# Modulation of the prompt: half of the low parts and the weight slices' low parts on GpSimd, the join's loads issued by SyncE

## The chip, the cores and the metric

The kernel runs on one core of one Trainium2 chip. A core has TensorE (PE in the profile, with its weight loads as PEld), VectorE (DVE), ScalarE (ACT), GpSimd (POOL) and SyncE (SP), which here only starts DMAs; SP, POOL and ACT can each start DMAs. The metric is the device time of one execution in microseconds (us): 1983.2 us before the change, the median of three runs (1982.81 to 1983.4).

## The reference

One layer of a decoder for a prompt of 1024 tokens and for 8 samples with one new token each. Before the input projection each row of x is modulated by a conditioning vector:

```python
mod = (silu(c) @ w_ada + b_ada)[:, None, :]
sh_a, sc_a, g_a, sh_f, sc_f, g_f = jnp.split(mod, 6, axis=-1)
u = x * (1 + sc_a) + sh_a                      # 1024 x 1024 for the prompt
h, gb, gc, cq, ckv, kr = split(u @ w_in)       # 3 x 512 conv columns, then 384 + 256 + 32 = 672
```

The three conv pieces feed a short gated convolution; the last 672 columns feed a latent attention. The samples attend to 8192 cached tokens each, read through a page table. Both outputs go through one output projection, a layer norm, a gated feed-forward layer and a second layer norm.

## The kernel before

The kernel is a row of stages, each a block with one instruction list for each engine, and a barrier of all engines between two stages. In order: the modulation vectors and the samples' projection; the decode attention over the caches (it ends near 365 us); the stage of this change, `phase_modulate_x` (367 to 413 us); `phase_low_rank`, the projection on the 672 columns (from 413 us); the conv columns; the prompt's attention; the output projection with the first layer norm; the feed-forward layer with the second.

Every matmul operand is kept as two fp32r numbers: a high part, which is the value rounded to fp32r as it is written, and a low part, which is the value minus the high part. `phase_modulate_x` makes both parts of u, turned so that the model dimension lies on the partitions (tile `U`: [128, high or low, 8, 1032]), and both parts of the 672 columns of w_in (`w_nat`, which lies in the tiles `mix_conv` for the high and `mix_attn` for the low parts).

The work is cut into 32 units (g, k): g is one of four groups of 256 tokens, k one of 8 blocks of 128 model columns. For a unit
- TensorE turns two 128x128 pieces of `x_nat` into one PSUM bank of four (L756); it waits until DVE has read the bank's last contents (`u_32`);
- ACT scales and shifts the bank, which writes the high part into `U` (L763);
- DVE computes the same again in full fp32 from PSUM into `u32` (L781), and subtracts the high part from it (L785): the low part. The L785 instruction has two inputs in SBUF.

After every fourth unit ACT copies one slice of w_in (128x672, L768), and DVE computes its low part (L789), again with two inputs in SBUF. There are 8 slices, numbered kk.

SP starts the loads, in the order of its list. For group g it waits for `turned >= 8*(g-1)` (the group whose half of `x_nat` is overwritten has been turned), loads 1 MB of x (L735), and then the slices k = 2g and 2g+1 (L740), each of which waits until slice k-2 has its low part (`wn_lo`), since `w_raw` has two halves. So x of group 2 comes in SP's list behind slice 3, which waits for the low part of slice 1, made after unit 7.

The instruction lists hold no loop over time: an engine runs its list strictly in order, and only semaphores join the lists.

Meanwhile POOL, with nothing else to do in this stage, starts the 24 small loads of `DecodeJoin.fetch`: 8 of `o_rows` (64.5 KB each, from DRAM), and 8 pairs of `lat_rows` (8 KB) and `s_rows` (32 bytes) within SBUF. They gather the decode attention's partial results by (sample, head); `weigh` in the next stage is the first to read them.

Of the kernel before, what the change touches and what calls it, by code (L numbers as in the profile page):

```python
# [13 lines left out]
F32 = mybir.dt.float32  # L14
# [3 lines left out]
ALU = mybir.AluOpType  # L18
# [3 lines left out]
P = 128  # L22
D = 1024
KD = D // P
SEQ = 1024
NS = 8
# [19 lines left out]
class Order:  # L46
# [10 lines left out]
    def wait(self):  # L57
        self.eng.wait_ge(self.sem, self.base + self.n)
# [11 lines left out]
class Core:  # L70
# [13 lines left out]
    def sem(self, name):  # L84

        self.stage_sems.append(self.nc.alloc_semaphore(name=name))
        return self.stage_sems[-1]
# [620 lines left out]
def phase_modulate_x(core, io, M):  # L708

    nc = core.nc  # L710
    ps, ident, modT, U = core.ps, core.ident, core.modT, M["U"]
    sem = core.sem
    with ExitStack() as scope:
        def sb(name, shape, dt=F32):
            return scope.enter_context(nc.sbuf_tensor(name, shape, dt))

        x_nat = sb("x_nat", [P, 2, 2, D])
        x_s = x_nat[0:NS, 1, 1]
        u32 = sb("u32", [P, 2, 256])
        u_s = sb("u_s2", [P, KD, NS])  # L720
        w_raw = sb("wn_raw", [P, 2, NAT])
        x_in, xs_in, wn_in = [sem("xa_in0"), sem("xa_in1")], sem("xs2_in"), [sem("wn_in0"), sem("wn_in1")]
        turned, u_hi, u_32, u_lo, wn_hi, wn_lo = (sem(n) for n in ("xa_turned", "u_hi", "u_32", "u_lo", "wn_hi", "wn_lo"))
        us_turned, us_order = sem("us_turned"), sem("us_order")
        x_d = io["x_prompt"][0].rearrange("(g a p) n -> g p a n", p=P, a=2)
        w_d = io["w_in"][0].rearrange("(k p) n -> k p n", p=P)
        units = [(g, k) for g in range(4) for k in range(KD)]
        with nc.Block() as block:
            @block.sync
            def _(sp):  # L730
                for g in range(4):
                    wait(sp, turned, 8 * (g - 1))
                    if g == 1:
                        sp.wait_ge(us_turned, 1)
                    sp.dma_start(x_nat[:, g % 2], x_d[g]).then_inc(x_in[g % 2], 16)  # L735
                    if g == 0:
                        sp.dma_start(x_s, io["x_sample"].rearrange("b s d -> (b s) d")).then_inc(xs_in, 16)
                    for k in (2 * g, 2 * g + 1):
                        wait(sp, wn_lo, k - 1)
                        sp.dma_start(w_raw[:, k % 2], w_d[k][:, 3 * CONV:]).then_inc(wn_in[k % 2], 16)  # L740

            @block.gpsimd
            def _(pool):
                M["join"].fetch(pool, io)

            @block.tensor
            def _(pe):
                pe.wait_ge(xs_in, 16)
                for k in range(KD):
                    last = pe.transpose(ps[:, 4, k * NS:(k + 1) * NS], x_s[:, k * P:(k + 1) * P], ident[0:NS, 0:NS])  # L750
                last.then_inc(us_turned, 1)
                for n, (g, k) in enumerate(units):
                    pe.wait_ge(x_in[g % 2], 16 * (g // 2 + 1))
                    wait(pe, u_32, n - 3)
                    for a in range(2):
                        last = pe.transpose(ps[:, n % 4, a * P:(a + 1) * P], x_nat[:, g % 2, a, k * P:(k + 1) * P], ident[:])  # L756
                    last.then_inc(turned, 1)

            @block.scalar
            def _(act):  # L760
                for n, (g, k) in enumerate(units):
                    act.wait_ge(turned, n + 1)
                    act.activation(U[:, 0, k, g * 256:(g + 1) * 256], ps[:, n % 4, 0:256], ACT.Identity,  # L763
                                   bias=modT[:, k, NS:NS + 1], scale=modT[:, KD + k, NS:NS + 1]).then_inc(u_hi, 1)
                    if n % 4 == 3:
                        kk = n // 4
                        act.wait_ge(wn_in[kk % 2], 16 * (kk // 2 + 1))
                        act.activation(M["w_nat"][0][:, kk], w_raw[:, kk % 2], ACT.Copy).then_inc(wn_hi, 1)  # L768

            @block.vector  # L770
            def _(dve):
                order = Order(dve, us_order)
                dve.wait_ge(us_turned, 1)
                order.then(dve.tensor_tensor(u_s[:], ps[:, 4, 0:64].rearrange("p (k s) -> p k s", s=NS),
                                             modT[:, KD:2 * KD, 0:NS], ALU.mult))
                order.then(dve.tensor_tensor(u_s[:], u_s[:], modT[:, 0:KD, 0:NS], ALU.add))
                order.then(dve.tensor_copy(U[:, 0, :, SEQ:], u_s[:]))
                order.then(dve.tensor_tensor(U[:, 1, :, SEQ:], u_s[:], U[:, 0, :, SEQ:].bitcast(F32), ALU.subtract))
                for n, (g, k) in enumerate(units):
                    dve.wait_ge(u_hi, n + 1)  # L780
                    dve.tensor_scalar(u32[:, n % 2], ps[:, n % 4, 0:256], modT[:, KD + k, NS:NS + 1], modT[:, k, NS:NS + 1],  # L781
                                      ALU.mult, ALU.add).then_inc(u_32, 1)
                    dve.wait_ge(u_32, n + 1)
                    at = U[:, :, k, g * 256:(g + 1) * 256]
                    dve.tensor_tensor(at[:, 1], u32[:, n % 2], at[:, 0].bitcast(F32), ALU.subtract).then_inc(u_lo, 1)  # L785
                    if n % 4 == 3:
                        kk = n // 4
                        dve.wait_ge(wn_hi, kk + 1)
                        dve.tensor_tensor(M["w_nat"][1][:, kk], w_raw[:, kk % 2], M["w_nat"][0][:, kk].bitcast(F32),  # L789
                                          ALU.subtract).then_inc(wn_lo, 1)  # L790


def phase_low_rank(core, io, M):
# [1304 lines left out]
def prompt(core, io, new_token):  # L2098
# [11 lines left out]
    with ExitStack() as scope:  # L2110
        def sb(name, shape, dt=F32):
            return scope.enter_context(nc.sbuf_tensor(name, shape, dt))

        M["cqT"], M["latT"] = sb("cqT_hl", [P, 2, KQ, SEQ], F32R), sb("latT_hl", [P, 2, KV, SEQ], F32R)
        with ExitStack() as inner:
            M["U"] = inner.enter_context(nc.sbuf_tensor("U", [P, 2, KD, TT], F32R))
            M["stateT"] = inner.enter_context(nc.sbuf_tensor("stateT", [P, KC, NS, 2], F32))
            M["convT"] = inner.enter_context(nc.sbuf_tensor("convT", [P, KC, 3], F32))
            with ExitStack() as join_scope:
                M["join"] = DecodeJoin(core, join_scope, new_token)  # L2120
                phase_modulate_x(core, io, M)
                core.end_stage()
                phase_low_rank(core, io, M)
                core.end_stage()
            phase_conv(core, io, M)
            core.end_stage()
        phase_prompt_attention(core, io, M)
        core.end_stage()
# [43 lines left out]
```

## Time and profile before

| | |
|---|---|
| median of the runs | 1983.2 us (1982.81 to 1983.4, 3 runs) |
| the profiled execution | 1985.05 us, of which the span from first to last instruction 1983.0 us |
| PE busy | 1693.2 us, 85% |
| DVE busy | 918.8 us, 46% |
| ACT busy | 492.5 us, 25% |
| POOL busy | 214.2 us, 11% |

The span is what the trace covers; all times in the rows are microseconds from its start. "Busy" is the time an engine works on instructions. In a stretch of the timeline each row has a start, a length, the engine, the line of the kernel, the operation and its tiles, and in brackets how long the engine had been idle before it and what ended that idleness. "SPq" rows are DMAs being started by SP: the length is the time that the start costs SP, not the transfer. "x2" says that neighbouring rows of one kind were merged, and then the length runs from the first start to the last end.

### The profile page before, as it was taken

The numbers are of one execution on the slowest core, as the hardware profiler recorded it, in microseconds if no ns is written. First come the engines' busy times: TensorE is split into PE (matmuls) and PEld (weight loads), VectorE is DVE, ScalarE is ACT, GpSimd is POOL, SyncE is SP. The second block draws the span as 40 slices with busy tenths as digits, with TensorE's granted clock in tenths as the row PEclk, the third lists the DMA queues.
The fourth block names the chain that finished last, engine by engine and source line by source line (L and its number), as shares of the span: only waits on it lengthen the run. The fifth ranks groups of instructions, "written<-read, shape, count | busy, mean of one in ns | idle before, by whom it ended". The sixth has DMA issues, their size and how long they took to land. (4 is left out here: it accounts for less than half of the span.)

```text
span 1983.0 us, 28362 instructions
## 1 busy us (share of the span) xinstructions
PE 1693.2 (85%) x11276; PEld 1454.1 (73%) x11276; DVE 918.8 (46%) x1624; ACT 492.5 (25%) x969; POOL 214.2 (11%) x183
## 2 busy tenths in 40 slices
PE   7966888578998788887879649999999999999981
PEld 2223444368998667666679649999999999999981
DVE  1138888454334545455434853344333424333337
ACT  0102222322111344443433331111211121112123
POOL 0023442200000202102002320000000000000006
PEclk9988989679999697878889869999999999999995
DMA  9639998420211000000041131211121122112013
GB/s 346 213 132 379 367 358 346 116 67 20 63 43 34 20 8 7 14 0 0 0 139 64 55 117 33 64 32 51 45 63 32 32 63 62 33 32 63 1 59 134
DMA packets 121212, 183.71 MB, mean 93 GB/s; under 512 B 17414, under 2 KB 86926, under 8 KB 112940
## 3 DMA queue, kind: packets, MB, share of 16 engines
q1 hardware_dynamic: 106876, 101.98, 16.4%
q0 software_dynamic: 12480, 76.11, 10.0%
q10 hardware_dynamic: 1776, 4.51, 0.6%
q8 instruction: 56, 0.92, 0.2%
q14 instruction: 24, 0.20, 0.0%
HBM read 172.31 MB, written 10.21 MB: 92 GB/s over the span
## 5 line engine op out<-in xcount | busy, mean ns | idle before, releaser
L1943 PE MATMUL ps<-mix_conv,wf_hl 128*128 128x384 f32 (+1 forms) x1584 | 272.6, 321 | 11.4 <-DVE wf_hl L1968 11.4
L1943 PE MATMUL ps<-mix_attn,wf_hl 128*128 128x384 f32 (+1 forms) x1584 | 271.0, 320 | 0.0
L1943 PEld LDWEIGHTS ps<-mix_conv,wf_hl 128*128 128x128 f32 x1584 | 255.3, 189 | 11.5 <-DVE wf_hl L1968 11.5
L1943 PEld LDWEIGHTS ps<-mix_attn,wf_hl 128*128 128x128 f32 x1584 | 253.7, 188 | 0.0
L1957 PE MATMUL ps<-hid,wd_hl 128*128 128x384 f32 (+1 forms) x1584 | 249.9, 319 | 0.0
L1957 PEld LDWEIGHTS ps<-hid,wd_hl 128*128 128x128 f32 x1584 | 248.8, 188 | 0.0
L1983 DVE TENSOR_TENSOR h<-ps,gate 128x384 f32<-128x384 f32 (+1 forms) x66 | 34.0, 515 | 321.7 <-PE ps L1943 321.7
L1998 DVE TENSOR_TENSOR acc<-ps,acc 128x384 f32<-128x384 f32 (+1 forms) x240 | 123.7, 515 | 93.5 <-PE ps L1957 93.5
L572 DVE STREAM_TRANSPOSE lat_T<-lat_raw 128x2048 f32<-128x2048 f32 x64 | 146.7, 2295 | 35.9 <-DMA lat_raw<-in_cache_latent,idx_l 35.7
L1014 PE MATMUL ps<-U,wc_hl 128*128 128x384 f32 (+1 forms) x864 | 138.4, 323 | 8.6 <-DVE wc_hl L1028 8.6
L1014 PEld LDWEIGHTS ps<-U,wc_hl 128*128 128x128 f32 x864 | 138.2, 191 | 8.9 <-DVE wc_hl L1028 8.9
L1612 POOL TENSOR_TENSOR ln_y<-ln_y,ln_g 128x1024 f32<-128x1024 f32 (+3 forms) x18 | 38.1, 2119 | 966.0 <-ACT ln_y L1602 965.9
L1923 ACT ACTIVATE hid<-h 128x384 fp32r<-128x384 f32 (+1 forms) x66 | 32.4, 490 | 258.1 <-DVE h L1983 258.1
L231 PE MATMUL ps<-w_ada_sb,cT 128*9 128x512 f32 x192 | 88.8, 618 | 1.5 <-DMA w_ada_sb<-in_w_ada 1.5
L1364 PE MATMUL ps<-QT,KT 97*128 97x512 f32 (+3 forms) x288 | 80.8, 396 | 5.8 <-ACT QT L1259 5.8
L468 PE MATMUL ps<-lat_T,q_block 128*32 128x256 f32 x1024 | 62.5, 399 | 21.8 <-DVE lat_T L572 21.8
L1377 PE MATMUL ps<-PT,V 128*65 128x512 f32 (+3 forms) x288 | 67.9, 352 | 14.5 <-ACT o_raw L1266 14.5
L1470 DVE TENSOR_REDUCE top<-ps 128x1 f32<-128x128 f32 (+3 forms) x64 | 48.1, 756 | 66.7 <-PE ps L1340 65.5
L454 POOL DMA_INDIRECT lat_raw<-in_cache_latent,idx_l x64 | 64.1, 1002 | 109.8 <-PE ps L480 100.4
L1475 DVE TENSOR_TENSOR PT<-prob,PT 128x512 fp32r<-128x512 f32 (+1 forms) x96 | 52.6, 554 | 50.3 <-ACT PT L1253 50.1
L1913 ACT ACTIVATE wd_hl<-wd_raw 128x1024 fp32r<-128x1024 f32 x22 | 23.2, 1055 | 197.0 <-PE ps L1957 197.0
L480 PE MATMUL ps<-lat_raw,p_T 128*8 128x256 f32 x1024 | 70.2, 409 | 1.6 <-ACT p_T L551 1.6
(312 smaller groups left out, 2280.9 us busy)
## 6 DMA issues: line engine op xcount, KB each, us to landing
w_ada_sb<-in_w_ada SPq DMA_DIRECT2D x12, 2048.0 KB, 8.4
wf_raw<-in_w_gate SPq DMA_DIRECT2D x22, 512.0 KB, 4.0
wf_raw<-in_w_up SPq DMA_DIRECT2D x22, 512.0 KB, 5.3
wd_raw<-in_w_down SPq DMA_DIRECT2D x22, 512.0 KB
wc_raw<-in_w_in SPq DMA_DIRECT2D x24, 256.0 KB, 3.2
x_nat<-in_x_prompt SPq DMA_DIRECT2D x4, 1024.0 KB, 7.5
wo_raw<-in_w_o SPq DMA_DIRECT2D x8, 512.0 KB, 4.1
ln_x<-in_x_prompt SPq DMA_DIRECT2D x8, 512.0 KB, 4.3
```

Of the source, the lines that this page charges most:

```text
L231: last = pe.matmul(ps[0:NS + 1, 1 + n % 2, :], cT[:, k, :], w_ada_sb[:, n % 3, k, :], start=k == 0, stop=k == KD - 1)
L454: pool.indirect_dma_start(raw[:, r].rearrange("p i d -> p (i d)"), None, lat_rows_d, bass.IndirectOffsetOnAxis(ap=idx_l[:, n // 8, g:g + 1 ...
L468: last = pe.matmul(ps[32 * j:32 * j + 32, PSC[u % 2], 0:256].rearrange("p (i t) -> p i t", t=32), qblk[:, u // 2, c, :], x, start=c == 0, ...
L480: last = pe.matmul(ps[32 * a:32 * a + H, PO[u % 2], 0:KVR], pT[:, u % 2, i, j, :], raw[:, n % RAW, i, :], start=j == 0 and i < 4, stop=j = ...
L572: dve.transpose(latT[:, n % TSL].rearrange("p i c t -> p (i c t)"), raw[:, n % RAW].rearrange("p i d -> p (i d)")).then_inc(lat_turned, 1)
L1014: last = pe.matmul(ps[:, u % 6, 0:tn], w, x, start=j == 0, stop=j == 3 * KD - 1)
L1364: last = pe.matmul(ps[:, 4 + n % 2, q0:], k, q, start=j == 0, stop=j == 2 and not diagonal)
L1377: last = pe.matmul(ps[0:VD + 1, 6, q0:], v, p, start=kb == 0 and j == 0, stop=n in LAST and j == 2)
L1475: dve.tensor_tensor(PT[:, n % NPT, 1, q0:], prob[:, n % NPR, q0:], PT[:, n % NPT, 0, q0:].bitcast(F32), ALU.subtract).then_inc(pt_lo, 1)
L1943: last = pe.matmul(ps[:, 2 * (q % 2) + g, 0:tn], a, x, start=j == 0, stop=j == 3 * KD - 1)
L1957: last = pe.matmul(ps[:, 4 + q % 4, 0:tn], a, x, start=j == 0, stop=j == 5)
L1998: dve.tensor_tensor(at, ps[:, 4 + q % 4, 0:tn], at, ALU.add).then_inc(added, 1)
```

## The change

In `phase_modulate_x`
- the low part of each odd unit (n % 2 == 1) is computed by POOL, not by DVE; the even units stay on DVE;
- the low parts of all 8 slices are computed by POOL, behind the odd unit that they follow;
- `u32` gets four buffers in place of two. DVE waits before unit n (odd, from 5 on) until POOL has read unit n-4;
- the 24 loads of the join are started by SP, behind the slices of group 1 and ahead of x of group 2.

DVE still computes the full fp32 value of every unit. In the changed file the lines stand a few further down (L735 has become L736, L740 L741, L781 L795, L785 L800; the new POOL lines are L751 and L755).

```diff
--- before.py
+++ after.py
@@ -716,15 +716,16 @@
 
         x_nat = sb("x_nat", [P, 2, 2, D])
         x_s = x_nat[0:NS, 1, 1]
-        u32 = sb("u32", [P, 2, 256])
+        u32 = sb("u32", [P, 4, 256])
         u_s = sb("u_s2", [P, KD, NS])
         w_raw = sb("wn_raw", [P, 2, NAT])
         x_in, xs_in, wn_in = [sem("xa_in0"), sem("xa_in1")], sem("xs2_in"), [sem("wn_in0"), sem("wn_in1")]
         turned, u_hi, u_32, u_lo, wn_hi, wn_lo = (sem(n) for n in ("xa_turned", "u_hi", "u_32", "u_lo", "wn_hi", "wn_lo"))
-        us_turned, us_order = sem("us_turned"), sem("us_order")
+        us_turned, us_order, u_lo_pool = sem("us_turned"), sem("us_order"), sem("u_lo_pool")
         x_d = io["x_prompt"][0].rearrange("(g a p) n -> g p a n", p=P, a=2)
         w_d = io["w_in"][0].rearrange("(k p) n -> k p n", p=P)
         units = [(g, k) for g in range(4) for k in range(KD)]
+        odd = lambda n: (n + 1) // 2
         with nc.Block() as block:
             @block.sync
             def _(sp):
@@ -738,10 +739,21 @@
                     for k in (2 * g, 2 * g + 1):
                         wait(sp, wn_lo, k - 1)
                         sp.dma_start(w_raw[:, k % 2], w_d[k][:, 3 * CONV:]).then_inc(wn_in[k % 2], 16)
+                    if g == 1:
+                        M["join"].fetch(sp, io)
 
             @block.gpsimd
             def _(pool):
-                M["join"].fetch(pool, io)
+                for n, (g, k) in enumerate(units):
+                    if n % 2:
+                        pool.wait_ge(u_32, n + 1)
+                        at = U[:, :, k, g * 256:(g + 1) * 256]
+                        pool.tensor_tensor(at[:, 1], u32[:, n % 4], at[:, 0].bitcast(F32), ALU.subtract).then_inc(u_lo_pool, 1)
+                    if n % 4 == 3:
+                        kk = n // 4
+                        pool.wait_ge(wn_hi, kk + 1)
+                        pool.tensor_tensor(M["w_nat"][1][:, kk], w_raw[:, kk % 2], M["w_nat"][0][:, kk].bitcast(F32),
+                                           ALU.subtract).then_inc(wn_lo, 1)
 
             @block.tensor
             def _(pe):
@@ -778,16 +790,14 @@
                 order.then(dve.tensor_tensor(U[:, 1, :, SEQ:], u_s[:], U[:, 0, :, SEQ:].bitcast(F32), ALU.subtract))
                 for n, (g, k) in enumerate(units):
                     dve.wait_ge(u_hi, n + 1)
-                    dve.tensor_scalar(u32[:, n % 2], ps[:, n % 4, 0:256], modT[:, KD + k, NS:NS + 1], modT[:, k, NS:NS + 1],
+                    if n % 2 and n >= 4:
+                        dve.wait_ge(u_lo_pool, odd(n - 4))
+                    dve.tensor_scalar(u32[:, n % 4], ps[:, n % 4, 0:256], modT[:, KD + k, NS:NS + 1], modT[:, k, NS:NS + 1],
                                       ALU.mult, ALU.add).then_inc(u_32, 1)
-                    dve.wait_ge(u_32, n + 1)
-                    at = U[:, :, k, g * 256:(g + 1) * 256]
-                    dve.tensor_tensor(at[:, 1], u32[:, n % 2], at[:, 0].bitcast(F32), ALU.subtract).then_inc(u_lo, 1)
-                    if n % 4 == 3:
-                        kk = n // 4
-                        dve.wait_ge(wn_hi, kk + 1)
-                        dve.tensor_tensor(M["w_nat"][1][:, kk], w_raw[:, kk % 2], M["w_nat"][0][:, kk].bitcast(F32),
-                                          ALU.subtract).then_inc(wn_lo, 1)
+                    if n % 2 == 0:
+                        dve.wait_ge(u_32, n + 1)
+                        at = U[:, :, k, g * 256:(g + 1) * 256]
+                        dve.tensor_tensor(at[:, 1], u32[:, n % 4], at[:, 0].bitcast(F32), ALU.subtract).then_inc(u_lo, 1)
 
 
 def phase_low_rank(core, io, M):
```

How the lists read. SP in this stage before, from x of group 0 (`x_nat` is x, `wn_raw` the slices of w_in):

```order
L735 DMA x_nat<-in_x_prompt 128x2x1024
L737 DMA x_nat<-in_x_sample 8x1024
L740 DMA wn_raw<-in_w_in 128x672 x2
L735 DMA x_nat<-in_x_prompt 128x2x1024
L740 DMA wn_raw<-in_w_in 128x672 x2
L735 DMA x_nat<-in_x_prompt 128x2x1024
L740 DMA wn_raw<-in_w_in 128x672 x2
```

The same list after the change, from x of group 1 to x of group 2; the pair L648, L649 stands eight times, and one time is shown:

```order
L736 DMA x_nat<-in_x_prompt 128x2x1024
L741 DMA wn_raw<-in_w_in 128x672 x2
L645 DMA o_rows<-o_scratch 8x8x258 x8
L648 DMA lat_rows<-lat_s 8x256
L649 DMA s_rows<-s_new 8x1
...
L736 DMA x_nat<-in_x_prompt 128x2x1024
L741 DMA wn_raw<-in_w_in 128x672 x2
```

Twenty-four DMA starts now stand between slice 3 and x of group 2.

DVE before, two units and the slice that follows them (units 2 and 3, slice 0, unit 4):

```order
L781 TENSOR_SCALAR u<-ps,modT 128x256
L785 TENSOR_TENSOR U<-u,U 128x256
L781 TENSOR_SCALAR u<-ps,modT 128x256
L785 TENSOR_TENSOR U<-u,U 128x256
L789 TENSOR_TENSOR mix_attn<-wn_raw,mix_conv 128x672
L781 TENSOR_SCALAR u<-ps,modT 128x256
```

DVE after the change, units 0 to 4 (`x2` are an odd unit and the even one behind it):

```order
L795 TENSOR_SCALAR u<-ps,modT 128x256
L800 TENSOR_TENSOR U<-u,U 128x256
L795 TENSOR_SCALAR u<-ps,modT 128x256 x2
L800 TENSOR_TENSOR U<-u,U 128x256
L795 TENSOR_SCALAR u<-ps,modT 128x256 x2
```

POOL after the change, from the start of the stage (before, the 24 DMA starts of `fetch` stood here):

```order
L745 UNCONDITIONAL_BRANCH
L751 ISA
L751 TENSOR_TENSOR U<-u,U 128x256 x2
L755 TENSOR_TENSOR mix_attn<-wn_raw,mix_conv 128x672
L751 TENSOR_TENSOR U<-u,U 128x256 x2
```

For four units DVE had nine instructions and has six; POOL has three.

## Rows read from the trace of the kernel before

**Rows 1.** Busy time by engine, from the first unit to the last (373 to 412.47).
```profile
core 0: us, PE busy (x) PEld busy (x) DVE busy (x) ACT busy (x) POOL busy (x), PEclk, DMA share, GB/s
373.00:412.47 39.47, 19.87 (x72) 11.53 (x72) 35.34 (x76) 21.79 (x40) 7.74 (x15) 0.50 0.59 155
```
**Rows 2.** Waits from 373 to 413: engine, line, waited for, us in total, times, longest.
```profile
PE ps L756 <- DMA x_nat<-in_x_prompt: 9.2, 3, 4.6
```
**Rows 3.** Timeline, DVE: first unit, four units with their slice, the last slice.
```profile
375.84 0.54 DVE L781 TENSOR_SCALAR u<-ps,modT 128x256 f32<-128x256 f32 x1 [0.32 <-ACT U L763]
...
402.77 0.85 DVE L789 TENSOR_TENSOR mix_attn<-wn_raw,mix_conv 128x672 fp32r<-128x672 f32 x1
403.54 0.54 DVE L781 TENSOR_SCALAR u<-ps,modT 128x256 f32<-128x256 f32 x1
404.11 0.42 DVE L785 TENSOR_TENSOR U<-u,U 128x256 fp32r<-128x256 f32 x1
...
407.20 0.85 DVE L789 TENSOR_TENSOR mix_attn<-wn_raw,mix_conv 128x672 fp32r<-128x672 f32 x1
...
411.62 0.85 DVE L789 TENSOR_TENSOR mix_attn<-wn_raw,mix_conv 128x672 fp32r<-128x672 f32 x1
```
**Rows 4.** Timeline, SP's DMA starts in this stage.
```profile
367.21 0.40 SPq L735 DMA_DIRECT2D x_nat<-in_x_prompt  x1
...
380.38 4.75 SPq L740 DMA_DIRECT2D wn_raw<-in_w_in  x2
385.18 0.43 SPq L735 DMA_DIRECT2D x_nat<-in_x_prompt  x1
...
395.18 0.43 SPq L735 DMA_DIRECT2D x_nat<-in_x_prompt  x1
```
**Rows 5.** Timeline, the beginning of groups 0, 2 and 3.
```profile
374.44 2.75 PE L756 MATMUL ps<-ident,x_nat 128*128 128x128 f32 x10
...
392.95 1.97 PE L756 MATMUL ps<-ident,x_nat 128*128 128x128 f32 x8 [3.02 <-DMA x_nat<-in_x_prompt]
...
394.69 0.54 DVE L781 TENSOR_SCALAR u<-ps,modT 128x256 f32<-128x256 f32 x1
...
400.36 1.11 PE L756 MATMUL ps<-ident,x_nat 128*128 128x128 f32 x4 [1.58 <-DMA x_nat<-in_x_prompt]
```
**Rows 6.** Timeline, POOL's DMA starts for the join, first kinds.
```profile
367.78 4.59 POOL L645 DMA_DIRECT2D o_rows<-o_scratch  x8 [33.99 <-POOLq L96]
372.36 0.55 POOL L648 DMA_DIRECT2D lat_rows<-lat_s  x1
```
**Rows 7.** Line L735, the four loads of x.
```profile
DMA to landing us min/median/max: 5.1/7.5/9.9
```
**Rows 8.** POOL's two-input instructions elsewhere: count, busy us, mean ns of one.
```profile
L1199 POOL TENSOR_TENSOR rot<-rot 32x512 f32<-32x512 f32 x16 | 20.5, 1279 | 242.2 <-DVE rot L1454 242.2
L1612 POOL TENSOR_TENSOR ln_y<-ln_y,ln_g 128x1024 f32<-128x1024 f32 x8 | 19.1, 2384 | 172.2 <-ACT ln_y L1602 172.0
L1612 POOL TENSOR_TENSOR ln_y<-ln_y,ln_g 128x768 f32<-128x768 f32 x8 | 14.6, 1831 | 791.0 <-ACT ln_y L1602 791.0
```
**Rows 9.** Timeline of the last layer norm, POOL and DVE.
```profile
1937.27 1.81 POOL L1614 TENSOR_TENSOR ln_y<-ln_y,ln_b 128x768 f32<-128x768 f32 x1
1939.04 1.98 POOL L1612 TENSOR_TENSOR ln_y<-ln_y,ln_g 128x768 f32<-128x768 f32 x1
...
1937.44 1.92 DVE L1612 TENSOR_TENSOR ln_y<-ln_y,ln_g 128x256 f32<-128x256 f32 x1
...
1944.78 0.41 DVE L1612 TENSOR_TENSOR ln_y<-ln_y,ln_g 128x256 f32<-128x256 f32 x1
```
**Rows 10.** Timeline, SP's starts of small transfers elsewhere, 4 and 6 of them.
```profile
363.79 1.28 SPq L606 DMA_DIRECT2D o_scratch<-o_sb  x4
652.27 3.61 SPq L1179 DMA_DIRECT2D uq_raw<-in_w_uq  x6
```
**Rows 11.** Timeline, the next stage: its first matmul, and the first read of the join's rows.
```profile
418.65 0.69 PE L873 MATMUL ps<-mix_conv,U 128*128 128x384 f32 x1
...
418.98 0.15 DVE L656 COPY m_all<-o_rows 64x2 f32<-64x2 f32 x1
```

## The prediction, as it was written before the changed kernel ran

> **What bounds the kernel now.** I read the busy times by engine first. Over the whole span TensorE is busy 85% of the time, but an average over stages says nothing of this one, so I cut out the stretch of the change with the view of windows. There DVE is busy 35.34 of 39.47 us, TensorE 19.87, ACT 21.79, and POOL only with 7.74 us of DMA starts [rows 1]. The timeline of DVE shows a fixed rhythm: from one slice (L789) to the next 4.43 us, and in it nothing idle [rows 3]. Eight such sets of four units are 35.4 us; DVE's first unit starts at 375.84 and its last slice ends at 411.62 + 0.85 = 412.47, which is 36.6 us. So DVE bounds the stage, and the other 1.2 us are a wait for x of group 1. The barrier behind it lets everything that follows begin, so a microsecond here is a microsecond of the kernel.
>
> The second thing to see is how close the next bound lies. The waits show TensorE idle 9.2 us, three times, for a load of x [rows 2]. That idleness is hidden today only since DVE is some units behind. SP starts x of group 2 at 385.18, TensorE first reads it at 392.95, and DVE takes its first unit at 394.69; x of group 3 is started at 395.18 and read at 400.36 [rows 4, 5]. Whoever delays the start at 385.18 by more than the 1.7 us between 392.95 and 394.69 (less the 1.4 us that a unit takes from TensorE to DVE, seen at 374.44 and 375.84 [rows 3, 5]) delays DVE. There is 0.3 us of slack, and no more.
>
> **The start of the stage.** POOL's 24 DMA starts at 367.78 and on [rows 6] go, and with them small transfers that ran beside the first loads. x of group 0 is started at 367.21 [rows 4]. The loads of x took 5.1 to 9.9 us to land [rows 7]; an undisturbed one takes 5.1, lands at 372.3, with the samples' rows and their eight small transposes ahead of the first unit 1.4 us later, 373.7 in place of 374.44. I take 0.8 us earlier (bounds 0 and 0.8). DVE then starts at 375.0, and x of group 1 lands in time: the idle 1.2 us go too.
>
> **The rhythm.** DVE loses the L785 of two units in four (0.42 us each) and L789 (0.85); what stays is 4 x 0.54 + 2 x 0.42 = 3.0 us [rows 3]. POOL gets two 128x256 and one 128x672 subtraction for each set. The trace has no such sizes on POOL, but three others: 1279 ns for 512 columns, 1831 for 768, 2384 for 1024 [rows 8]. They lie on a line, 2.16 ns a column and 172 ns besides, which gives 0.73 us for 256 columns and 1.62 us for 672. I allow 0.08 us between two of them (an estimate: the two POOL rows at 1937.27 and 1939.04 stand with nothing between them [rows 9], so it may be less), and a set costs POOL 2 x 0.73 + 1.62 + 3 x 0.08 = 3.31 us. So POOL, not DVE, sets the rhythm: 3.31 in place of 4.43. The bounds: in proportion to the 768 columns, without a fixed part, 0.61 and 1.60, a set of 3.06; and at most the next larger row of each, 1.28 and 1.83, a set of 4.63, no better than before. I take the line, as three rows lie on it.
>
> **DVE and POOL at once.** In the last layer norm a DVE instruction with two SBUF inputs, 128x256, took 1.92 us when it began 0.17 us behind a POOL instruction, and ended 0.28 us after that one's end; the same instruction alone took 0.41 us. The POOL instruction behind it took 1.98 us in place of 1.81 [rows 9]. So the two are done one after the other. Both of DVE's remaining L785 in a set are such instructions; L781 reads PSUM and is not. POOL works nearly all the time, so most of the L785 wait for a POOL instruction, and POOL then waits up to 0.28 us for DVE. I take 0.2 us for each of the two L785 of a set as POOL's loss: 3.7 us a set (bounds 3.31, and the 4.5 of a rival below).
> The Trainium skill (SBUF — State Buffer, Who interferes with whom) has it as a rule: a DVE instruction with two SBUF inputs and a GpSimd instruction that reads SBUF exclude each other for the whole instruction. The rows agree. Without the rule the sum below would be 1.5 us less.
>
> **SP's list.** This is the term that decides. SP reaches the 24 starts of the join when slice 3 is started, and that waits for the low part of slice 1. With DVE at 375.0, unit 3's value is there after 3.0 + 0.3 us of lock, 378.3; POOL's unit 3 ends at 379.1, slice 0 at 380.8, slice 1 one set later, 384.3 (384.78 before, where SP could start slice 3; the end of the row at 380.38 is that start [rows 4]). The start of slice 3 costs 0.4 us: 384.7. Then 24 starts. SP's starts of small transfers stand 0.32 us apart (1.28 us for four), and 0.60 us apart where there are three dimensions on 128 partitions (3.61 us for six) [rows 10]; x itself costs 0.43 [rows 4]. I take 0.45 for the 8 of o_rows, which have three dimensions, and 0.34 for the 16 others: 3.6 + 5.5 = 9.1 us. The bounds are 24 x 0.32 = 7.7, and 24 x 0.60 = 14.4.
> So x of group 2 is started at 393.8, not at 385.18. All that is queued behind the 24 starts is late: slices 4 and 5, x of group 3, slices 6 and 7. Meanwhile TensorE, ACT, DVE and POOL finish group 1 by about 390 and stand still. x of group 2 lands 5.1 (like group 3) to 7.7 us later (like group 2; 392.95 - 385.18); I take 6.4: 400.2. DVE's unit 16 starts 1.4 us later, 401.6. x of group 3, some 1.3 us of starts behind, is there before unit 24 is due.
> The Trainium skill (DMA: Bandwidth & Descriptors, Issuing engines are not separate DMA queues) says that issuing from several engines saves only the time to initiate, "which is usually small relative to the DMA itself". Here the rows speak against it: 24 starts at 0.32 us or more outweigh the 5.1 to 7.7 us of the load that stands behind them. By the page this term would be small; that is rival A.
>
> **To the end of the stage.** From unit 16, POOL's first instruction can start after 0.54 + 0.42 + 0.54 = 1.5 us, then four sets: 1.5 + 4 x 3.7 = 16.3 less 0.2 for the last, 16.1: the stage ends at 417.7, against 412.47.
>
> **The sum.** 417.7 - 412.47 = +5.2 us. In parts: the start -0.8, the 16 later units 1.7 us less (17.8 us from 394.69 to 412.47, now 16.1), DVE's start of them 401.6 - 394.69 = +6.9; the start's gain is already in that last term, so the sum is +6.9 - 1.7 = +5.2. Behind the barrier nothing changes: the join's rows are first read at 418.98, 0.3 us behind the stage's first matmul [rows 11], and were started 20 us before. The profiled execution took 1985.05 us, and would take 1990.3; it stands 1.85 us above the median of 1983.2, so I forecast 1983.2 + 5.2 = 1988.4 us.
>
> **Rivals.**
> A. The starts cost SP next to nothing, and the split works: faster. Place: the start of x of group 2, which would be at 385; landed at 391.4, unit 16 at 392.8, the end 16.1 us later, 408.9: -3.6 us; with the early landing of 5.1 us and the rhythm of 3.31 it is 385.0 + 5.1 + 1.4 + 14.7 = 406.2, which is -6.3, 1976.9. It decides where the 24 starts take under 9.1 - 5.2 = 3.9 us, 0.16 us each. For it: the engines other than DVE have 18 us free [rows 1]. Against it: the shortest spacing that SP shows is twice that [rows 10]. Chance 7%.
> B. The lock costs more: where a slice on POOL (1.62 us) covers a L785, DVE's next values come late and POOL idles behind them; a set costs DVE 3.0 + 1.3 + 0.2 = 4.5. Four sets at 4.5 in place of 3.7: +3.2, and slice 1 later by 0.8: 1992.4. For it: the row of 1.92 us. Against it: POOL has queued work while DVE waits. Chance 11%.
> C. The 24 transfers, spread over few partitions, still occupy the queue when x of group 2 enters it, and it lands as late as group 1 did beside POOL's, 9.9 us: +3.5, 1991.9. Chance 10%.
> D. POOL's instructions cost their upper bounds; a set of 4.63: slice 1 at 386.6, the end at about 423.6: 1994. Chance 5%.
> E. Cheap starts, an early landing and no loss to the lock together cancel the delay: 384.7 + 7.7 + 5.1 + 1.4 + 14.7 = 413.6, +1.1: 1984.3. This is the low end of my forecast; beyond it lies a remainder of 5% with no difference at all.
>
> **How the numbers follow.** My forecast, +1 to +9 us, has 62%. What a measurement can tell from no change is about 0.2%, 4.0 us, so I split it at 1987.2, a little below its middle: 36 slower, 26 the same. A is 5 faster and 2 the same; B, C and D are 26 slower; the remainder of 5 the same. Together: faster 5%, the same 33%, slower 62%. The range takes the lower bounds (-0.7, with 3.06 a set) and the upper ones of the starts and the landing (+5.3 and +1.3 on the sum): 1982.5 to 1995.5.
>
> **What would show it.** Right: SP's 24 starts stand between 384.5 and 394, x of group 2 behind them; TensorE idles some 10 us for it in one piece, where before it was 3.0; slices on POOL take 1.6 us, and single L800 take over 1 us. If x of group 2 is started before 389, I am wrong on the starts; if the stage ends at 417 to 418 with POOL busy all along instead of idle at 390 to 401, I am right by accident. A first POOL instruction far above 0.73 us would point to code that is fetched late, which I price at nothing since POOL is free from 367 to 377.

## The result, and the profile after

The changed kernel took 1988.72 us (median of 20 runs), the kernel before 1984.03 us on the same chips: the ratio is 1.0024, with a 95% interval from 1.0016 to 1.0032, or 3.2 to 6.3 us. It is slower, by 4.8 us where 5.2 were forecast (1988.4). Ratios leave out disturbed runs; the only one among all kernels was a run of e8 below, at 5746.7 us.

The profiled execution took 1989.14 us, with a span of 1987.3. Its stage starts 2.85 us earlier than the one before (364.36 against 367.21), as the decode attention ended earlier; over all the kernels below this start lies anywhere from 363.2 to 374.4, so it says nothing of the change. From here all times of the stage are counted from SP's first start of x. From there to the last low part it takes 51.55 us (415.91 - 364.36), and took 45.26. To the first matmul of the next stage it takes 57.84 us, and took 51.44: +6.4 us. What follows took 1564.3 us before and 1565.1 after, so the difference lies in this stage.

The timeline of SP's DMA starts, which answers to [rows 4]; the columns are start, length, queue, line, tiles:

```profile
364.36 0.40 SPq L736 DMA_DIRECT2D x_nat<-in_x_prompt  x1
...
377.98 3.63 SPq L741 DMA_DIRECT2D wn_raw<-in_w_in  x2
381.65 2.77 SPq L645 DMA_DIRECT2D o_rows<-o_scratch  x8
384.46 0.73 SPq L648 DMA_DIRECT2D lat_rows<-lat_s  x1
385.24 0.58 SPq L649 DMA_DIRECT2D s_rows<-s_new  x1
...
393.75 0.56 SPq L649 DMA_DIRECT2D s_rows<-s_new  x1
394.36 0.45 SPq L736 DMA_DIRECT2D x_nat<-in_x_prompt  x1
```

The 24 starts fill SP from 381.65 to 394.3 without a gap, 12.7 us, and x of group 2 is the next start. It stood 17.97 us into the stage before and stands at 30.00 now.

The timeline of TensorE at the beginning of group 2, and of DVE, POOL and the next stage's first matmul, which answers to [rows 3, 5, 11]:

```profile
399.33 2.67 PE L768 MATMUL ps<-ident,x_nat 128*128 128x128 f32 x10 [16.53 <-DMA x_nat<-in_x_prompt]
...
386.11 0.53 DVE L795 TENSOR_SCALAR u<-ps,modT 128x256 f32<-128x256 f32 x1
400.65 0.54 DVE L795 TENSOR_SCALAR u<-ps,modT 128x256 f32<-128x256 f32 x1 [14.01 <-ACT U L775]
...
404.42 1.80 POOL L755 TENSOR_TENSOR mix_attn<-wn_raw,mix_conv 128x672 fp32r<-128x672 f32 x1
406.18 1.59 POOL L751 TENSOR_TENSOR U<-u,U 128x256 fp32r<-128x256 f32 x2
407.73 1.79 POOL L755 TENSOR_TENSOR mix_attn<-wn_raw,mix_conv 128x672 fp32r<-128x672 f32 x1
...
414.32 1.59 POOL L755 TENSOR_TENSOR mix_attn<-wn_raw,mix_conv 128x672 fp32r<-128x672 f32 x1
...
422.20 0.69 PE L883 MATMUL ps<-mix_conv,U 128*128 128x384 f32 x1
```

TensorE waits 16.5 us in one piece for x of group 2, and through it DVE stands still for 14.0 us, where the wait for this load was 3.0 us of TensorE's time and none of DVE's [rows 5]. When data is there, the rhythm on POOL is 3.31 us for four units (404.42 to 407.73), against 4.43 on DVE [rows 3].

The windows view of the stretch from the first unit to the last, which answers to [rows 1]:

```profile
370.15:415.91 45.76, 18.77 (x72) 10.88 (x72) 27.17 (x52) 20.94 (x40) 25.54 (x24) 0.50 0.40 132
```

DVE is busy 27.2 us, not 35.3, and POOL 25.5 us, where the 7.7 before were DMA starts. No engine is busy for more than 60% of the stretch: nothing that computes bounds it any longer.

The source view of L736, the four loads of x from start to landing, which answers to [rows 7]:

```profile
DMA to landing us min/median/max: 5.2/6.4/7.7
```

### The profile page after: what moved, and what is told of

Its sections match the earlier page's. It is cut to its first block and busy times, and to the rows that moved or that the text cites. A ratio compares the mean times of both kernels' runs of the same rounds, so it can differ in the third digit from the quotient of the medians.

```text
span 1987.3 us, 28376 instructions
## 1 busy us (share of the span) xinstructions
PE 1688.9 (85%) x11276; PEld 1452.8 (73%) x11276; DVE 911.1 (46%) x1600; ACT 491.1 (25%) x969; POOL 226.8 (11%) x183
## 5 line engine op out<-in xcount | busy, mean ns | idle before, releaser
L1953 PE MATMUL ps<-mix_conv,wf_hl 128*128 128x384 f32 (+1 forms) x1584 | 272.7, 321 | 11.1 <-DVE wf_hl L1978 11.1
L468 PE MATMUL ps<-lat_T,q_block 128*32 128x256 f32 x1024 | 66.5, 418 | 22.6 <-DVE lat_T L572 22.6
L1485 DVE TENSOR_TENSOR PT<-prob,PT 128x512 fp32r<-128x512 f32 (+1 forms) x96 | 52.6, 554 | 50.3 <-ACT PT L1263 50.1
L468 PEld LDWEIGHTS ps<-lat_T,q_block 128*32 128x32 f32 x1024 | 33.9, 121 | 51.3 <-issue 34.6
```

Of the source, the lines that this page charges most:

```text
L468: last = pe.matmul(ps[32 * j:32 * j + 32, PSC[u % 2], 0:256].rearrange("p (i t) -> p i t", t=32), qblk[:, u // 2, c, :], x, start=c == 0, ...
L1485: dve.tensor_tensor(PT[:, n % NPT, 1, q0:], prob[:, n % NPR, q0:], PT[:, n % NPT, 0, q0:].bitcast(F32), ALU.subtract).then_inc(pt_lo, 1)
L1953: last = pe.matmul(ps[:, 2 * (q % 2) + g, 0:tn], a, x, start=j == 0, stop=j == 3 * KD - 1)
```

## The experiments

Two theories stood against each other. Theory S: SP's 24 starts hold x of group 2, and the division of work by itself gains. Rival L: DVE and POOL exclude each other, which eats the gain, and the starts cost little. The column "stage" runs from SP's first start of x to the last low part, "to matmul" to the first matmul of the next stage, both from the trace; the ratio is that of the runs to the kernel before.

| kernel | stage | to matmul | ratio (95% interval) |
|---|---|---|---|
| before | 45.3 | 51.4 | |
| the change | 51.6 | 57.8 | 1.0024 (1.0016 to 1.0032) |
| starts on SP, old division (e1) | 54.4 | 62.0 | 1.0048 (1.0035 to 1.0061) |
| new division, starts on POOL (e2) | 43.9 | 53.1 | 1.0010 (0.9997 to 1.0022) |
| starts spread over SP's waits (e3) | 43.8 | 50.8 | 0.9999 (0.9988 to 1.0010) |
| starts behind x of group 2 (e5) | 49.0 | 56.4 | 1.0032 (1.0021 to 1.0042) |
| even units' values in PSUM (e6) | 50.3 | 57.3 | 1.0031 (1.0022 to 1.0039) |
| x first, starts spread (e8) | 42.3 | 49.4 | 0.9992 (0.9979 to 1.0005) |
| e8 with the values in PSUM (e9) | 41.5 | 49.0 | 0.9972 (0.9960 to 0.9984) |
| e8 with slice 2 ahead of x (e10) | 40.8 | 47.8 | 0.9981 (0.9971 to 0.9991) |
| e10 with the values in PSUM (e11) | 40.7 | 47.7 | 0.9972 (0.9959 to 0.9985) |

The column "to matmul" and the ratios agree within some 2 us but for e9, whose runs are 3 us better than its trace. Each kernel has one trace, and its ratio is to the kernel before on the same chip. In most of the variants some 0.8 us of what the stage gains is gone again by the first matmul: from the last low part to it 6.2 us pass before, and 7.0 to 7.1 in e3, e6, e8, e10 and e11. No run tells why.

**e1: the starts alone.** The kernel before, and on SP

```diff
+                    if g == 1:
+                        M["join"].fetch(sp, io)
```

with the call on POOL removed.

> Half of the change alone: DVE computes all low parts as before, and the 24 starts of the join stand on SP behind slice 3. Stage length is counted from SP's first start of x to the last low part: 45.3 us before, 51.6 with the whole change. Theory S (the 24 starts, 12.7 us on SP, hold x of group 2): x of group 2 starts 12.7 us later, DVE's unit 16 some 9 us later, and with DVE's old rhythm of 4.43 nothing comes back: stage 54 to 55, the kernel 9 us slower (ratio 1.0045). Rival L (the loss of the change lies in DVE and POOL excluding each other, the starts are hidden): stage 45 to 48, ratio under 1.0015.

The waits of this kernel (who waited for whom, us in total, times, longest):

```profile
PE ps L754 <- DMA x_nat<-in_x_prompt: 14.2, 1, 14.2
DVE u L779 <- ACT U L761: 11.0, 2, 10.6
```

Stage 54.4 us, ratio 1.0048. x of group 2 starts 30.2 us into the stage, not 18.0. This half costs 9.1 us of stage by itself, in one wait for x of group 2, with POOL computing nothing. That is theory S.

**e2: the division alone.** The changed kernel, with

```diff
-                    if g == 1:
-                        M["join"].fetch(sp, io)
...
             def _(pool):
+                M["join"].fetch(pool, io)
```

> The other half alone: POOL takes the low parts as in the change, but starts the join's loads first, as before. Theory S: POOL is free some 13 us after the stage's start, about 4 us after its first low part is due; then eight sets of 3.31 us: stage 40 to 44, the kernel 1 to 5 us faster than before (ratio 0.9975 to 0.9995). Rival L: no faster than before, ratio 1.000 or above.

The stage is 1.4 us shorter than before, as theory S has it, but the time is not: 1.0010, which is rival L's number. The timeline at the end of the stage shows most of the reason.

```profile
412.61 1.59 POOL L754 TENSOR_TENSOR mix_attn<-wn_raw,mix_conv 128x672 fp32r<-128x672 f32 x1
417.00 0.33 SPq L837 DMA_DIRECT2D gq<-in_g_q  x1
```

From the last low part to SP's first start of the next stage 2.8 us pass, where it was 0.8 us in the kernel before (412.47 to 413.25) and 0.8 in the changed kernel (415.91 to 416.72). Another 1.0 us goes between that start and the first matmul (6.4 us, where it was 5.4). Of the profiled kernels only this one both starts the join's DMAs on POOL and computes there. What takes the 2.0 us at the barrier is open; no run tells it.

**e3: the starts where SP waits.**

```diff
+                parts = M["join"].fetch_parts(sp, io)          # the same 24 starts, one by one
+                some = lambda n: [next(parts) for _ in range(n)]
...
                     sp.dma_start(x_nat[:, g % 2], x_d[g]).then_inc(x_in[g % 2], 16)
+                    some((0, 10, 4, 2)[g])
...
-                    if g == 1:
-                        M["join"].fetch(sp, io)
+                    if g == 0:
+                        some(8)
```

> The whole change, but the 24 starts are put where SP waits: 8 behind the slices of group 0, 10 behind x of group 1, 4 behind x of group 2, 2 behind x of group 3. Theory S: x of group 2 starts some 17.4 us into the stage (30.0 with the change), DVE's unit 16 starts near 25, then 15.3 us as measured: stage 39 to 42, the kernel 4 to 6 us faster than before (ratio 0.997 to 0.998). Rival L: the rhythm, not SP, sets the time: stage 45 or more, ratio 1.000 or above.

The same work by the same engines, in another order of one list: x of group 2 starts 17.1 us into the stage, as expected, and the stage is 7.8 us shorter than with the change; the ratio is 0.9999. The loss is gone, but so is the gain: the stage is 43.8 us, not 39 to 42, and the ratio is not the 0.997 to 0.998 of theory S. The waits say what is left:

```profile
PE ps L779 <- DMA x_nat<-in_x_prompt: 10.5, 3, 5.9
```

Three waits for x, of 5.9, 0.3 and 4.3 us: x of group 1 now lands 11.1 us after its start, with o_rows started ahead of it (5.3 us in e5, where nothing of the join stands ahead of it), and x of group 3 starts only behind the low part of slice 3.

**e5: the starts behind x of group 2.**

```diff
                     sp.dma_start(x_nat[:, g % 2], x_d[g]).then_inc(x_in[g % 2], 16)
+                    if g == 2:
+                        M["join"].fetch(sp, io)
```

> The whole change, but the 24 starts stand directly behind x of group 2 rather than ahead of it, in one piece. Theory S: x of group 2 is on time and x of group 3 is late: it starts near 17.8 + 12.7 + 1 = 31.5 us, lands near 37, unit 24 at 38.4 in place of 31.6; two sets and 1.5 us later the end: stage 45 to 47, ratio 0.9995 to 1.001: half of the loss of the change is gone, not all. Rival L: no different from the change, ratio 1.002 to 1.003.

x of group 2 starts at 17.3 us and x of group 3 at 31.8, as expected. But the stage was 49.0, not 45 to 47, and the runs, 1.0032, cannot tell it from the change (here theory S missed and the rival's number held). The waits for loads say what I had left out:

```profile
PE ps L768 <- DMA x_nat<-in_x_prompt: 14.3, 3, 9.4
ACT mix_conv L780 <- DMA wn_raw<-in_w_in: 9.8, 3, 8.1
```

TensorE waits 9.4 us for group 3 and also 4.8 for group 2: that load is seen even when it is started on time. But DVE's longest stop between two units, 7.7 us, is neither. ACT waits 8.1 us for slice 4, which stands behind the 24 starts as well (started 30.9 us into the stage), and all units of group 2 behind unit 19 wait with it. Whatever SP starts late has a reader, not only x. The trace's 4.9 us to the next matmul lie in the interval of 4.2 to 8.3 us.

**e6: what the exclusion costs.** DVE keeps an even unit's value in PSUM, and its subtraction then has one input in SBUF:

```diff
-                    dve.tensor_scalar(u32[:, n % 4], ps[:, n % 4, 0:256], ...
+                    full = u32[:, n % 4] if n % 2 else ps[:, 5 + n % 4 // 2, 0:256]
+                    dve.tensor_scalar(full, ps[:, n % 4, 0:256], ...
```

> The change as it is, but the full value of an even unit goes to PSUM, not to SBUF, so that DVE's subtraction has only one input in SBUF. Theory S with the lock as I priced it (DVE and POOL exclude each other, but POOL's own work sets the rhythm): L800 takes about 0.42 us every time (0.43 to 1.83 now), POOL's slices 1.60 in place of 1.79, the rhythm falls from 3.31 to about 3.1, and the stage, which still waits for x of group 2, by 1 us: 50.5; ratio 1.0015 to 1.003, hardly to be told from the change. Rival L (the lock costs the change its gain): the stage falls by 4 us or more, ratio under 1.001.

The instructions of this stage by line, of the changed kernel and then of e6 (count, busy us, mean ns):

```profile
L755 POOL TENSOR_TENSOR mix_attn<-wn_raw,mix_conv 128x672 fp32r<-128x672 f32 x8 | 13.8, 1719 | 0.0
L751 POOL TENSOR_TENSOR U<-u,U 128x256 fp32r<-128x256 f32 x16 | 12.3, 783 | 59.5 <-DVE u L795 59.5
L800 DVE TENSOR_TENSOR U<-u,U 128x256 fp32r<-128x256 f32 x16 | 11.4, 714 | 0.6
```

```profile
L755 POOL TENSOR_TENSOR mix_attn<-wn_raw,mix_conv 128x672 fp32r<-128x672 f32 x8 | 12.8, 1605 | 0.0
L751 POOL TENSOR_TENSOR U<-u,U 128x256 fp32r<-128x256 f32 x16 | 11.5, 728 | 59.3 <-DVE u L796 59.3
L801 DVE TENSOR_TENSOR U<-ps,U 128x256 fp32r<-128x256 f32 x16 | 6.8, 424 | 0.5
```

DVE's subtraction takes 424 ns every time, not 714 on the mean, and all POOL instructions lose their excess. The rhythm falls to 2.93 us, from one slice on POOL to the next:

```profile
406.87 1.60 POOL L755 TENSOR_TENSOR mix_attn<-wn_raw,mix_conv 128x672 fp32r<-128x672 f32 x1
...
409.80 1.61 POOL L755 TENSOR_TENSOR mix_attn<-wn_raw,mix_conv 128x672 fp32r<-128x672 f32 x1
```

So the exclusion cost 0.38 us a set. The stage gained 1.3 us; the runs, 1.0031, do not tell it from the change. Rival L is out.

**e8 and e9: x ahead of the slices.** The start of x of group 2 goes ahead of slices 2 and 3, x of group 3 between slices 4 and 5, and the 24 starts behind x of group 1 (14), slice 3 (4), slice 5 (4) and slice 6 (2). e9 adds the edit of e6.

> The change with another order of SP's list and nothing else: x of a group stands ahead of the slice that it followed (x2 ahead of slices 2 and 3, x3 between slices 4 and 5), and the 24 starts are spread over SP's waits behind x of group 1 (14, then 4, 4 and 2). With the starts spread alone the stage took 43.8 us, and TensorE waited 6.0 us for x of group 1 (o_rows ahead of it), and 4.3 for x of group 3 (started only after the low part of slice 3). Theory S (a load of x takes 5 to 6 us, and is seen whenever SP reaches it less than that ahead of its group): each x is there in time, POOL sets the rhythm throughout: 8.0 + 1.5 + 8 x 3.31 = 36 us, ratio 0.995 to 0.997. Rival L: the rhythm is not kept once the engines never stand still, and the stage stays above 41 us.

> The last kernel together with the even units' values in PSUM. Theory S with the lock: with no wait for a load left, what POOL loses to DVE's two-input instructions is now on the path: rhythm 3.1 in place of 3.31, stage 34.5 in place of 36, 1.5 us shorter; ratio 0.994 to 0.997, not to be told from the last kernel by the runs, but by the trace. Rival (the lock costs nothing where POOL sets the rhythm): the same stage length within 0.3 us.

The waits of e8 for loads:

```profile
ACT mix_conv L806 <- DMA wn_raw<-in_w_in: 8.4, 4, 6.2
...
PE ps L794 <- DMA x_nat<-in_x_prompt: 0.6, 1, 0.6
```

TensorE's waits are gone and another has come: ACT waits 6.2 us for slice 2, and since ACT's list is in order, the units behind it wait too. I took the cause to be that the slice is queued behind 1 MB of x, which the next two kernels test. The stage was 42.3 us, not 36, and the runs show no difference from before. e9 was 0.9 us shorter in the trace (1.5 expected), at 41.5 us and not 34.5; its runs are faster than before, 0.9972, by some 0.3%.

**e10 and e11: slice 2 ahead of x of group 2 again.**

```diff
-                some(14)
+                some(12)
+                load_w(2)
                 load_x(2)
-                load_w(2)
                 load_w(3)
```

> As the kernel with x first and the starts spread, but slice 2 goes back ahead of x of group 2 (12 starts, slice 2, x2, slice 3, then as there). That kernel took 42.3 us: ACT waited 6.2 us for slice 2, which was queued behind 1 MB of x. Theory S (what is missing is only the order of two loads): ACT no longer waits for slice 2, x2 starts near 14 us and lands near 20, and the stage takes 37 to 38.5 us; ratio 0.995 to 0.998. Rival: the wait moves to x of group 2 or 3 and the stage stays above 41.

> The same with the even units' full values in PSUM. The rhythm was 2.93 us in place of 3.31 in the two runs that have it. Theory S: stage 35.5 to 37.5 us, and the fastest of all: ratio 0.994 to 0.997. Rival (with a rhythm under 3 us the loads of x, some 5.5 us each and started only when the group before last is turned, are the bound): the stage is not shorter than in e10 by more than 0.5 us.

The waits of e10 for loads:

```profile
ACT mix_conv L806 <- DMA wn_raw<-in_w_in: 6.5, 4, 3.3
...
PE ps L794 <- DMA x_nat<-in_x_prompt: 3.5, 2, 3.1
```

Stages of 40.8 and 40.7 us: better, and 2 to 3 us above what I expected. Ten us of waiting for loads are left in e10, in pieces of up to 3.3. The order of the two loads is not the whole cause. In e11, with the same list of SP, slice 2 again stands ahead of x of group 2, and yet:

```profile
ACT mix_conv L806 <- DMA wn_raw<-in_w_in: 8.4, 4, 5.5
```

From its start to ACT's read slice 2 took 7.0 and 7.4 us behind x (e8, e9), and 5.4 and 7.5 us ahead of it (e10, e11), where in the changed kernel, with no load of the join started shortly before, it took 3.0. The windows of e11 while ACT waits, and of the changed kernel while x of group 2 is under way:

```profile
378.00:382.00 4.00, 2.63 (x9) 1.15 (x8) 2.31 (x6) 0.89 (x2) 3.19 (x4) 0.50 1.10 159
396.00:400.00 4.00, 0.67 (x3) 0.67 (x4) 0.00 (x0) 0.00 (x0) 0.00 (x0) 0.50 0.96 380
```

The last two numbers are the busy share of the DMA engines and GB/s. They are busy throughout in both, and move 159 GB/s (285 in the same stretch of e10) where they move 380 for the load of x alone. In e3, while x of group 1 is late, it is 171 (371 to 381), and in the kernel before, where that load took 9.9 us beside POOL's transfers, 207 (375 to 384). In all of these o_rows (8 x 64.5 KB) had been started a few us earlier. So the transfers of the join, and not only their starts, look to be what slows the loads here; no run leaves o_rows out, so that is not shown. Even without them, the two buffers of a set of slices are tight: at the rhythm of 3.31 us four slices of the changed kernel each held ACT for 0.7 to 1.0 us. More buffers were not tried. e11 gains nothing over e10 in the trace, which is its rival's number. e9, e10 and e11 are all ahead of both kernels (0.9972, 0.9981, 0.9972); their intervals overlap, so the runs do not put them in order.

**e4 and e12: what a start costs.** The changed kernel with `lat_rows` loaded from DRAM, and in e12 also into neighbouring partitions:

```diff
-            pool.dma_start(self.lat_rows[h::H, :], self.lat_s[:])
+            pool.dma_start(self.lat_rows[h::H, :], io["new_latent_sample"].rearrange("l b s r -> (l b s) r"))      # e4
+            pool.dma_start(self.lat_rows[h * H:(h + 1) * H, :], io["new_latent_sample"][0, h, 0].partition_broadcast(H))  # e12
```

> The change as it is, but the 8 lat_rows are loaded from the copy of the same values that the first stage stores in DRAM, not from SBUF. In the change the 8 starts of o_rows (DRAM to SBUF) stand 0.35 us apart, the 16 of lat_rows and s_rows (SBUF to SBUF) 0.61. Theory K (the kind of the source sets what a start costs SP): lat_rows' starts fall to about 0.33, s_rows' stay at 0.61, the 24 take 12.7 - 8 x 0.28 = 10.5 us, and the stage is 2 us shorter, 49.5. Rival P (what sets it is that a start comes behind another of few partitions, or the strided rows of the target): both stay at 0.6 and the stage at 51.5.

> The change as it is, but each of the 8 loads of lat_rows fills 8 partitions that lie side by side (from one row in DRAM, read 8 times) instead of every eighth partition. With the source in DRAM and every eighth partition a start still cost 0.61 us, as from SBUF. Theory T (the target's stride over partitions sets the cost): these 8 starts fall to about 0.35, those of s_rows stay at 0.61; the 24 take 10.5 us and the stage 49.5. Rival Q (a start costs 0.6 whenever the target has one row on each of 8 partitions, or comes behind many others): no change, 12.7 and 51.6.

The starts of `lat_rows` in the change, in e4 and in e12 (min, median, max in ns):

```profile
L648 SPq DMA_DIRECT2D lat_rows<-lat_s x8: 564/565/731, 384.5 to 393.1; - x8
```

```profile
L648 SPq DMA_DIRECT2D lat_rows<-out_new_latent_sample x8: 563/563/717, 387.6 to 396.4; - x8
```

```profile
L648 SPq DMA_DIRECT2D lat_rows<-out_new_latent_sample x8: 303/458/463, 383.8 to 391.8; - x8
```

Both kernels have one run each, and are read by their traces alone. The kind of the source does nothing (stage 51.8; theory K is out). In e12 they cost 0.46 us, and the first of them, right behind o_rows, 0.30: neither the 0.35 of theory T nor the 0.56 of its rival (the 24 took 11.9 us, the stage 50.9). Part of the cost goes with the shape; e12 changes the partitions written and reads one row eight times at once, so it does not tell which of the two. The rest seems to hang on what was started just before, since in e12 the first start of s_rows behind the cheap one took 0.73. What sets it stays open.

## Why the prediction was right

The mechanism is the one forecast: the split speeds the units up, SP's list delays a load by more. e1 and e3 show it from both sides, +9.1 us of stage with the starts alone and -7.8 us from the change by moving them. The size, +5.2 us forecast, lies between the runs (4.8, from 3.2 to 6.3) and the trace (6.3 at the end of the stage). That it is so near is in part luck, as single terms were off and mostly cancel:

| term | forecast | measured in the changed kernel |
|---|---|---|
| DVE's first unit, earlier by | 0.8 | 0.6 (8.63 to 8.02 into the stage) |
| low part of slice 1, into the stage | 17.1 | 16.9 |
| the 24 starts | 9.1 (7.7 to 14.4) | 12.7 |
| x of group 2, start to TensorE | 6.4 (5.1 to 7.7) | 5.0 |
| from unit 16 to the end | 16.1 | 15.3 |
| rhythm of four units | 3.7 | 3.31 |

- **The starts.** The mis-sized term: I took 0.34 us for each of the 16 starts of lat_rows and s_rows, by the nearest row, o_scratch [rows 10], and they stand 0.61 us apart; the 8 of o_rows, taken at 0.45, stand 0.35 apart. The upper bound came from the loads that start 0.60 us apart [rows 10], and it was the better row for the many. The error is +3.6 us; the landing (-1.4), the last 16 units (-0.8) and the low part of slice 1 (-0.2) take most of it back, so that the stage ends only 1.1 us beyond the sum. A nearer row had been overlooked: POOL's own starts of the same 24 loads [rows 6], the first at 367.78 and this the last:

```profile
380.15 0.58 POOL L649 DMA_DIRECT2D s_rows<-s_new  x1
```

They took POOL 12.95 us, with 0.57 for each of o_rows and 0.52 for each of the others. On SP it is 0.35 and 0.61, so the total agrees better than its parts, but it lies much nearer than 9.1.
- **The rhythm.** POOL's instructions take 0.73 and 1.60 us, as the line through three sizes gave (0.73 and 1.62). The exclusion costs 0.38 us a set, as priced (0.4). What was wrong was the 0.08 us between two of them: their recorded times overlap by 0.04 to 0.05 us (in e6: 2.93 = 2 x 0.73 + 1.60 less 3 x 0.04). With that the set is 3.31 with the exclusion, where I had it without.
- **Two sums** of the prediction do not come out by its own terms: one set of 3.7 behind slice 0 at 380.8 is 384.5, not 384.3, and the top of the range, +5.2 with +5.3 and +1.3, is 1995.0, not 1995.5. Neither changes the forecast.
- **The Trainium skill** (DMA: Bandwidth & Descriptors, Issuing engines are not separate DMA queues) calls the time to initiate usually small beside the DMA. That compares one start with its own DMA. One start cost 0.30 to 0.73 us here, and no trace tells when the small loads landed, so the runs do not test the sentence. What decided was the sum over a list, 12.7 us for 24 starts against 5.0 us for the load behind them. Rival A, which I drew from it, is out by e1.
- **Rival B**, a costlier lock, is out by e6, and by the rhythm of 3.31. **Rival C**, a landing of 9.9 us, is out: 5.0. It may be right elsewhere: in e3, with o_rows started ahead of it, x of group 1 landed after 11.1 us. **Rival D** is out, as POOL's instructions cost what the line gave.
- **What would show it** held for the most part: the starts begin 17.3 us into the stage, as forecast, the wait is in one piece, slices on POOL take 1.6 to 1.8 us. TensorE's wait was 16.5 us, not 10. x of group 2 was read 2.0 us later into the stage than forecast (35.0 against 33.0); and I had counted the wait from where all engines are done with group 1, but TensorE, which runs up to four PSUM banks ahead, was done 18.4 us into the stage, 3.8 us before DVE. The sign of several L800 over 1 us did not come: one took 1.83 us, the others 0.4 to 0.8. It seems that POOL's slice rarely caught DVE's subtraction since POOL's short instructions had held DVE back already.

## What to carry to other kernels

A queue that only starts DMAs is an engine like any other: count its starts, and price each by a row of the same shape. Twenty-four small transfers that moved 0.6 MB held a 1 MB load for 12.7 us. Put where SP waits, the same starts no longer held it, but the load that then stood behind o_rows landed after 11.1 us (e3): a transfer has a price besides its start. Before work is taken off the bounding engine, look at how late each load would be if that engine were faster: here x was, by the prediction's sum, 0.3 us from being seen, and e5, e8 and e10 each met the next load instead of the gain, above all a slice of w_in. And where VectorE and GpSimd share work, a VectorE operand in PSUM removes the exclusion (2.93 us a set against 3.31).

## What had not been expected

- A start of a small DMA on SP costs 0.30 to 0.73 us, for transfers of 32 bytes as for 8 KB, and 0.61 us apart for these rows whether they come from SBUF or DRAM (e4).
- With POOL starting DMAs and computing in one stage, the barrier behind it took 2.8 us, not 0.8 (e2).
- A slice of 336 KB held ACT for 6.2 us when it was queued behind 1 MB of x (e8), and still for 5.5 us when it stood ahead of it (e11): the order of two loads within the queue is not all that counts.
- The DMA engines were busy throughout both at 159 GB/s (e11, with o_rows started shortly before) and at 380 (a load of x alone): their busy share alone does not say what they move.
